# Latent attention: the probabilities turned by VectorE and GpSimd in seven of eight turns, the value products four panels later

**Trace summary.** One profiled execution on the slowest core, in us unless ns is written; L12 is line 12 of the kernel. 1 busy time (PEld: TensorE's weight loads), 2 busy tenths in 40 slices (PEclk: granted clock), 3 DMA queues, 4 the chain that ended last, 5 costly groups with the idle time before them and its releaser, 6 DMA issues.

```text
span 2664.2 us, 42464 instructions
## 1 busy us (share of the span) xinstructions
PE 2652.7 (100%) x14640; PEld 2292.5 (86%) x14640; DVE 1889.9 (71%) x2947; ACT 1392.0 (52%) x2090; POOL 61.2 (2%) x84
## 2 busy tenths in 40 slices
PE   9999999999999999999999999999999999999998
PEld 8888888888888888888888888888888888888887
DVE  6766778888778777776777656666776575675675
ACT  5544467765556555565555545554554343443443
POOL 0000000000000111000000000000000000000000
PEclk9999999999999999999999999999999999999999
DMA  7755565555673545665555555555556556556554
GB/s 281 215 194 189 190 217 186 179 192 185 189 252 127 177 142 163 206 209 182 189 181 182 184 190 177 180 175 176 200 177 202 191 187 192 194 187 199 191 184 133
DMA packets 120444, 502.25 MB, mean 189 GB/s; under 512 B 9344, under 2 KB 9728, under 8 KB 82720
## 3 DMA queue, kind: packets, MB, share of 16 engines
q1 hardware_dynamic: 115312, 479.76, 53.9%
q0 software_dynamic: 4032, 20.03, 2.3%
q10 hardware_dynamic: 1008, 1.26, 0.1%
HBM read 492.58 MB, written 8.43 MB: 188 GB/s over the span
## 4 chain that ended last, share of the span: by engine, by line
PE 98%; DVE 1%; ACT 1%; DMA 0%; DVEq 0%; issue 0%; ACTq 0%; SPq 0%
PE pj L1906 44%; PE pj L1912 22%; PE pj L1936 7%; PE pj L1940 7%; PE pj L1939 7%; PE mx L1906 1%; PE pj L2380 1%; PE mx L1954 1%; PE mx L1912 1%; PE pj L2098 1%; PE mx L2338 1%; PE pj L2383 0%; PE mx L2268 0%; PE mx L2269 0%; PE mx L2356 0%; DMA xT<-in_mem 0%
## 5 line engine op out<-in xcount | busy, mean ns | idle before, releaser
L994 DVE TENSOR_TENSOR w_lo<-raw,w_hi 128x1024 fp32r<-128x1024 f32 (+1 forms) x1010 | 1131.9, 1127 | 481.4 <-ACT w_hi L535 467.6
L535 ACT ACTIVATE w_hi<-raw 128x1024 fp32r<-128x1024 f32 (+1 forms) x1010 | 980.4, 976 | 714.8 <-PE pj L1906 327.1
L1906 PE MATMUL pj<-hs,w_hi 128*128 128x512 f32 x3664 | 1163.7, 398 | 0.1
L1912 PEld LDWEIGHTS pj<-hs,w_lo 128*128 128x128 f32 x3664 | 688.3, 188 | 161.9
L1912 PE MATMUL pj<-hs,w_lo 128*128 128x256 f32 x3664 | 720.4, 278 | 0.0
L1906 PEld LDWEIGHTS pj<-hs,w_hi 128*128 128x128 f32 x3664 | 561.8, 189 | 4.8 <-issue 1.9
L1906 PE MATMUL pj<-ys,w_hi 128*128 128x512 f32 x1200 | 377.3, 396 | 0.3 <-DVE w_lo L1067 0.3
L542 ACT ACTIVATE half<-pj 128x256 f32<-128x256 f32 x355 | 134.6, 379 | 350.7 <-PE pj L1912 329.7
L1912 PEld LDWEIGHTS pj<-ys,w_lo 128*128 128x128 f32 x1200 | 225.4, 188 | 53.2
L1912 PE MATMUL pj<-ys,w_lo 128*128 128x256 f32 x1200 | 235.9, 278 | 0.0
L1936 PE MATMUL pj<-w_hi,ys 128*128 128x512 f32 x560 | 218.4, 390 | 0.0
(11 more groups left out here) (370 smaller groups left out, 2234.6 us busy)
## 6 DMA issues: line engine op xcount, KB each, us to landing
raw<-in_w_up SPq DMA_DIRECT2D x64, 1024.0 KB, 4.9
raw<-in_w_down SPq DMA_DIRECT2D x64, 1024.0 KB, 5.7
raw<-in_w_ssd SPq DMA_DIRECT2D x48, 1024.0 KB, 4.8
raw<-in_w_ret_a SPq DMA_DIRECT2D x48, 1024.0 KB, 4.9
raw<-in_w_ret_b SPq DMA_DIRECT2D x48, 1024.0 KB, 4.9
raw<-in_w_out SPq DMA_DIRECT2D x64, 640.0 KB, 4.0
raw<-in_w_gate SPq DMA_DIRECT2D x32, 1024.0 KB, 4.8
raw<-in_w_mla SPq DMA_DIRECT2D x32, 512.0 KB, 3.5
```

The source lines that it names most:

```text
L535: A(hi, w, ACT.Copy).then_inc(hi_ready, 1)
L994: TT(lo, w, hi.bitcast(F32), ALU.subtract).then_inc(split_ready, 1)
L1906: ins = mm(bank, w_hi[:, s + g, u], moving[t], start=opens and t == 0, stop=False)
L1912: ins = mm(bank[:, 0:T], w_lo[:, s + g, u], moving[t][:, 0], start=False, stop=closes and t == order[-1])
```

**Timings so far.**

| | us |
|---|---|
| time before, median of 3 runs | 2665.8 (2665.54 to 2666.95) |
| profiled execution, its own time | 2665.75 |
| its span | 2664.2 |
| PE busy | 2652.7 (100% of the span) |
| DVE busy | 1889.9 (71%) |
| ACT busy | 1392.0 (52%) |
| POOL busy | 61.2 (2%) |

**Reference program.**

```python
def causal_block_attention(q, k, v):          # l_ = 256, 16 heads, dk = 128 + 64, blocks of 128 queries
    ...
    def one_block(args):
        q_blk, i = args
        s = jnp.einsum('bqhd,bkhd->bhqk', q_blk, k).astype(jnp.float32) * scale
        q_pos = i * Q_BLOCK + jnp.arange(Q_BLOCK)
        s = jnp.where(k_pos[None, :] <= q_pos[:, None], s, -jnp.inf)
        p = jax.nn.softmax(s, axis=-1).astype(v.dtype)
        return jnp.einsum('bhqk,bkhv->bqhv', p, v)

def odd_layer(...):
    ...
    q = (rms_norm(c_q, mla_q_norm_w) @ mla_w_uq).reshape(b_, l_, MLA_HEADS, MLA_NOPE + MLA_ROPE)
    kv = (rms_norm(c_kv, mla_kv_norm_w) @ mla_w_ukv).reshape(b_, l_, MLA_HEADS, MLA_NOPE + MLA_V)
    ...
    y_c = causal_block_attention(q_full, k_full, v) * jax.nn.silu(z_c)
```

**Patch.** In turns 0 to 6 VectorE transposes `s_` in place in blocks of 32x32 (one instruction of 128x768), behind the four scalings, and GpSimd puts the blocks in their places with 16 instructions of 32 partitions by 6x32 elements into `pt_`. TensorE's six transposes and ScalarE's copy of those turns go; the last turn keeps them. The value products move from panel 0, tile 4 of the next turn to its panel 3, tile 4. `pt_` moves to other columns of the same buffer. GpSimd does its rotary products of a turn ahead of the 16 copies of that turn.

```diff
@@ gpsimd
+            def turned(i):
+
+                src = s_.rearrange("p (b m y) -> p m b y", b=6, m=4)
+                dst = pt_.rearrange("p (b q y) -> p q b y", b=6, q=4)
+                pool.wait_ge(S["mem_pt"], Count(4, 2, 1)(1, 1))
+                pool.wait_ge(S["mla_probs_scaled"], i * 1 + 1)
+                for m in range(4):
+                    for q in range(4):
+                        to, it = dst[32 * m:32 * m + 32, q], src[32 * q:32 * q + 32, m]
+                        if m == q == 0:
+                            nc.gpsimd.tensor_tensor(to, it, ones[0:32, 0:32].unsqueeze(1).to_broadcast([32, 6, 32]), ALU.mult)
+                        else:
+                            nc.gpsimd.tensor_copy(to, it)
+                pool.drain().then_inc(S["mla_pt_copied"], 1)
@@ scalar
-                    if j == 7:
-                        act.wait_ge(S["mla_pt"], i * 1 + 1)
+                    if closing and j == 7:
+                        act.wait_ge(S["mla_pt"], 1)
                         A(pt_.rearrange("p (u c) -> p u c", u=2), mx[:, 3:5, 0:384],
                           ACT.Copy).then_inc(S["mla_pt_copied"], 1)
+                    if j == 7:
                         copy_half("mla", i, 7)
@@ vector
                                 ins = TS(e, e, pstat[:, k:k + 1], None, ALU.mult)
+                        if not closing:
+                            dve.drain()
+                            ins = v.transpose(s_, s_)
                         ins.then_inc(S["mla_probs_scaled"], 1)
@@ tensor
-                inside = {5: {4: scores}, 7: {5: turned}}
+                inside = {5: {4: scores}}
                 if opening:
-                    inside = {5: {4: scores, 10: lambda: turn_probs(1)}, 7: {0: last_memory_values, 5: turned}}
+                    inside = {5: {4: scores, 10: lambda: turn_probs(1)}, 7: {0: last_memory_values}}
                 else:
-                    inside |= {0: {4: lambda: mla_values(i)}}
+                    inside |= {3: {4: lambda: mla_values(i)}}
+                if closing:
+                    inside |= {7: {5: turned}}
```

More of the change, by code:

```diff
@@ L289, in run, with attention @@
                 body(last)
+        def attention(engine, body):
+            last = SHAPES["mla"][1] - 1
+            body(0, opening=True)
+            with engine.Fori(1, last) as i:
+                body(i)
+            body(last, closing=True)
         NORM = {"ssd": 0, "b_latent": 4, "q": 5, "kv": 6, "b_final": 7, "b_ret": 8, "ret_a": 9, "ret_b": 13, "b_mlp": 17}
@@ L355, in build @@
         qn_, kn_, vt_, vrow_, zz_, zt_, qr, qro = carve(1024, [512] * 6 + [256] + [256])
-        s_, pt_, mask = kv[:, 0:768], xflat[:, 3200:3968], xflat[:, 1536:1920]
+        s_, pt_, mask = kv[:, 0:768], xflat[:, 2048:2816], xflat[:, 1536:1920]
         qn, kn, vtm = ([w[:, 0:256], w[:, 256:512]] for w in (qn_, kn_, vt_))
@@ L490, in _, with mla_body, rope @@
             pool.dma_start(mask, mla_mask).then_inc(S["mask_loaded"], 16)
-            def mla_body(i):
+            def mla_body(i, opening=False, closing=False):
+                if opening:
+                    rope(i)
+                    turned(i)
+                    pool.wait_ge(S["y_mem"], 8)
+                    pool.dma_start(xflat[:, 0:1536], x_spill[:, 0:1536]).then_inc(S["x_loaded"], 16)
+                    return
+                rope(i)
+                if not closing:
+                    turned(i)
+            def turned(i):
[11 more added lines that the diff above has]
+                pool.drain().then_inc(S["mla_pt_copied"], 1)
+            def rope(i):
                 pool.wait_ge(evacuated, outputs("mla", i)(2, 1 + NB))
@@ L497, in mla_body @@
                 ins.then_inc(S["rope_turned"], 1)
[L498 to L501, removed]
+            attention(pool, mla_body)
             pool.wait_ge(S["x_loaded"], 48)
@@ L854, in _, with mla_body @@
             memq_body(1)
-            def mla_body(i, opening=False):
+            def mla_body(i, opening=False, closing=False):
                 O = outputs("mla", i)
@@ L890, in mla_body @@
                 A(zt_, zz_, ACT.Tanh, scale=0.5).then_inc(S["mla_tanh"], 1)
-            mla_body(0, True)
-            run(act, "mla", mla_body, 1)
+            attention(act, mla_body)
             residual("out1", 2)
@@ L1657, in mla_body @@
                         mem_gate(1)
-            mla_body(0, True)
-            run(dve, "mla", mla_body, 1)
+            attention(dve, mla_body)
             mla_gate(8)
@@ L2320, in _ @@
             pe.wait_ge(S["lat_ready"], 6)
-            mla_body(0, True)
-            run(pe, "mla", mla_body, 1)
+            attention(pe, mla_body)
             mla_values(8)
```

**Predicted.** TensorE, busy throughout the latent attention, was taken as the bound. Its 4.6 us gain was cancelled by VectorE's transposition; 3 us of wait and about 3 of contention were added: 2671.5 us predicted, between 2662 and 2682.

**After the run.** The edit cost 0.72% of the run time.

| | before | after |
|---|---|---|
| time, median | 2665.87 us (2665.54 to 2666.95, 4 runs) | 2685.14 us (2684.82 to 2685.6, 4 runs) |
| span of the profiled execution | 2664.2 us | 2683.8 us |
| ratio | | 1.0072, 95% interval 1.006 to 1.0084 |

What follows compares the result with a forecast made beforehand.

Steps and rivals of the forecast that it cites:

- should just be done by panel 3: GpSimd's 16 copies, 8 to 13 us a turn, end before TensorE's value products in panel 3; no wait counted.
- The gain of at most 4.6 us: TensorE without its six transposes: 0.66 us a turn, 4.6 us in seven turns, 0.17%; all of it staying meant 2661.2 us.
- The transposition ahead of the splits: VectorE's 0.9 us against 0.3 us slack cancels the gain at panel 0; panel 1 waits 0.4 us more, some 3 us.
- GpSimd beside VectorE: Copies hold four VectorE instructions ahead of panel 1, 0.3 to 1 us a turn, 2 to 7 us in all.

**Why the prediction was wrong.**

The main cause: the changed kernel is 19.3 us slower (2685.1 against 2665.9 us) because GpSimd's 16 copies, 10.9 us a turn, end after TensorE has come to the value products in panel 3, and TensorE waits there in each turn. With the value products moved on into panel 4, where no such wait is left, the kernel took 2674.6 us, and with only half of the copies, value products in their place, it took 2674.6 us too: 10.5 of the 19.3 us go with this one wait. Of these, 8.3 us are six turns of 1.38 us; some 1.8 us come in turn 1, where GpSimd's drain ended 3.0 us after the last copy and TensorE ran at its lower clock for 3.4 us.

The prediction said that the copies, 8 to 13 us, "should just be done by panel 3", and put no time on it. This is the step that failed: a wait that it put at nothing without a reason. The duration was right (10.9 us), though no row was named for it. What was wrong was to leave a deadline at "just" without working it out. In the kernel with half of the copies, where nothing in panel 3 waits, the value products start 9.8 us behind the first copy. The window thus lay inside the predicted 8 to 13 us, so that most of this range was already too late. The whole change needs 10.9 us and 0.2 us until TensorE starts, 1.3 us over the window; the wait in panel 3 is 1.16 us, and a steady turn is 1.38 us longer than with half of the copies.

The step also hid that the path is closed: scores, softmax, transposition, copies, value products, the rest of panels 3 and 4, and then the scores of the next turn. Once its length is over that of TensorE's own work it sets the turn, and what is added to it or taken from it counts in full, while shortening the other waits gives nothing. The runs showed this three times. Leaving the transposition out (copies kept) gave 0.96 us a turn, which is its 0.98 us, and left the wait in panel 3 as it was. Moving the value products 1.04 us later gave 0.97 us a turn. And putting VectorE's transposition behind the first of its three splits of weight panels took away the wait at panel 0 and yet made a steady turn 0.31 us longer, because the ring got longer by that much (the kernel took 2690.6 us; 1.6 us of the loss was a stretch at the lower clock).

Why the copies are that long, the trace shows too. The 13 copies of GpSimd with no VectorE instruction beside them took 0.34 us each, the 81 beside a split of VectorE 0.65 us on the average. From 0.69 us for the first and 0.38 us from start to start for the others, 16 undisturbed copies would be about 6.4 us, an estimate, and in time. So VectorE's hold on GpSimd is in all likelihood what makes them late; no run took the splits away to show it.

The rest of the sum, in order of the prediction:

- The gain of at most 4.6 us (0.66 us a turn by the missing transposes of TensorE): with neither the transposition nor the copies, the kernel took 2664.3 us, a gain of 1.3 us. The removal made panel 1 wait 0.25 us a turn for VectorE's scaling of the gate, and in turn 1 an output's copying out waits 1.45 us behind VectorE's work for the attention over the memory ahead of this one, which the value products in panel 0 had covered. The prediction held 4.6 us as the most there was to gain and took its losses from there; with the value products in panel 3 it was under a third of that.
- The transposition ahead of the splits: predicted at 0.9 us, cancelling the gain and costing 3 us net. It takes 0.98 us, and the kernel with the transposition and no copies took 2669.6 us, 4.0 us over the kernel before: 0.42 us in each steady turn (28.24 against 27.82), as the prediction's 0.4, and the rest in turn 1. This term held.
- GpSimd beside VectorE: predicted at 2 to 7 us, some 3 in the sum. Measured 5.0 us: 2674.6 us with all copies and no wait for them, against 2669.6 without copies. VectorE's three splits behind the softmax take 3.20 us beside the copies and 2.65 us without, or with ScalarE's copies in place of GpSimd's. Half of the copies cost the same 5.0 us, so it is the first ones, beside these splits, that count. The Trainium skill, SBUF — State Buffer, under "SBUF: two separate sides", says that a VectorE instruction with two SBUF inputs and a GpSimd instruction that reads SBUF lock each other out of a shared pair of ports for a whole instruction. The runs agree: both sides are slowed (the first placing takes 1.48 us beside the long split and 0.69 us elsewhere), and a split beside a copy of ScalarE takes as long as one without (0.55 against 0.56 us).

So, with the time from runs: -1.3 (both new works left out), +5.3 (the transposition), +5.0 (the copies' hold on VectorE), +10.5 (the wait for their end), together 19.5 us, where 19.3 were measured (the kernel before varied by 0.3 us between the sets of runs). The parts hold in this order only: with the copies there and the ring the longest, leaving the transposition out gives 6.7 us and not 5.3. The first three come to 2674.6 us, inside the predicted range of 2662 to 2682.

Two more runs show that the same work is nearly free where there is slack: in the kernel before, 16 such copies that nobody waits for cost 1.5 us (a single wait of 1.0 us in one turn), and a transposition that nobody uses 2.3 us in all. What the change did was to add the work and take away the slack at once, by taking TensorE's transposes out of panel 7 and the value products out of panel 0.

No form of the idea that was run beat the kernel before. Even free of its new work it gives 1.3 us, and ScalarE as the one that copies, tried in two orders, took 2699.5 and 2680.0 us (the products in panel 4), since its copies (0.36 us each, 5.8 us a turn) go ahead of splits and outputs that TensorE needs. A mix of GpSimd and ScalarE was not tried.

**What to carry to other kernels.**

Work taken off the limiting engine shortens the deadlines of all the others, so subtract it from their slack first; here 0.66 us less left VectorE late by itself. When a result moves to an engine that takes 10 us for it, write down its start, its duration and the moment it is wanted; if that path closes on itself from turn to turn and is longer than the limiting engine's own work, its length is the turn's, and relieving other waits gives nothing. A product put later in the order is cheap cover for such a path (1 us later gave 1 us a turn back), but what it covered at its old place must be counted.

**What the runs showed of the hardware.**

VectorE's transposition in blocks of 32x32 of 128x768 fp32 takes 0.98 us, in all turns within 0.01 us. The Trainium skill, Vector Engine (DVE) Microarchitecture Reference, section 3.8, says that the transposing front-end sustains one element per cycle and lane. The traces hold this one size only, 1.27 ns an element with the fixed part in it, so no run here shows the rate by itself.

A copy of 32 partitions by 192 fp32 elements takes GpSimd 0.34 us with no VectorE instruction beside it and 0.44 us at the median; in a row of 15 beside VectorE's splits one starts every 0.63 us. ScalarE takes 0.35 to 0.37 us for the same, whatever runs beside it. So 16 copies of a sixteenth of the data each cost 10.9 us on GpSimd and 5.8 us on ScalarE, where ScalarE's one copy of the whole 128x768 from PSUM took 0.80 us: a sixteenth of the data, on 32 of 128 partitions, costs nearly half of the whole. How much of that is the fixed part of an instruction and how much the partitions left idle, no run parts.

GpSimd's drain behind the copies ends 0.05 to 0.15 us after the last copy, but 3.0 us after it the first time (3.02 in the changed kernel, with half of the copies and with the products in panel 4, 3.10 with the copies that nobody waits for). Its cause is open.

TensorE's granted clock fell to 0.50, the 1.2 GHz level, for 3.4 us in turn 1 of the changed kernel, behind waits of 0.54 and 1.88 us. With the products in panel 4 the same two waits, 0.5 and 1.9 us, stood there and the clock stayed at 1.00.
